# VectorE's dot products of expert rows take the normalised x from SBUF instead of PSUM

## The chip, the cores and the metric

One Trainium2 chip, of which the kernel uses one core. The core has a matrix engine (TensorE; PE in the profile), three engines for element-wise work (VectorE, or DVE; ScalarE, or ACT; GpSimd, or POOL), a sync engine that issues transfers (SP), sixteen DMA engines, an on-chip memory of 128 partitions (SBUF) and eight accumulation banks (PSUM). The metric is the device time of one execution in microseconds, as the median of several runs.

## What is computed

One transformer layer on 256 tokens of width 2048: a mixer of three kinds of attention, a feed-forward part that picks experts for each token, a gated projection, and norms between them. The change lies in the feed-forward part, which for every token picks 8 x 16 = 128 of 16,384 experts. Each expert has one row of `u` and one of `v`, both of 2048 numbers:

```
def tok_fn(args):
    xc, ec, gc = args                 # 128 tokens, their 128 experts, the gates
    act = gelu(einsum('td,tkd->tk', xc, u[ec]))
    return einsum('tk,tkd->td', gc * act, v[ec])
```

`xc` is the hidden state after its norm. The first `einsum` is what the change touches: for every token and each of its 128 experts, the dot product of x with the expert's row of `u`.

## The kernel before

The 256 tokens are two tiles of 128, one token on each partition. Eight heads and two tiles make sixteen steps; in each step every token has 16 experts of one head. Steps 0 to 7 belong to tile 0, steps 8 to 15 to tile 1.

A row fetch is one indirect DMA issued by GpSimd (L797): it reads one expert index per partition from the small SBUF tile `expert` and brings a row of 8 KB to each partition, 1 MB in all, into one of eight ring buffers (`early_rows`, `rows`; step 0 has a ring of four). VectorE takes the rows in order (L1695): one `scalar_tensor_tensor` multiplies the row by x, writes the products over the row, and its accumulator gives the dot. It signals `eaten`, and GpSimd, which runs up to eight rows ahead, waits for that signal before it overwrites a ring buffer.

x as VectorE reads it there lies in PSUM. ScalarE copies the normalised tile `xn` from SBUF, where the norm has put it, to four banks of PSUM: `copy_first_x` (L1134) for tile 0 before the first step, `copy_x(1)` (L1213) for tile 1 behind its work for step 3. The semaphore `x_copied` tells VectorE (L1759, L1769).

From step 4 on, one of the 16 rows of a step, row 8, is not VectorE's. GpSimd fetches it into a buffer of its own (L762), multiplies it by `xn` in four pieces of 512 columns (`side_product`, L772), and ScalarE sums the products (`side_dot`). The pieces for one step are made while the rows of the next are fetched, ahead of fetches 3 to 6.

Between the dots of a step VectorE chooses the experts of the next step: after dots 0 to 5 it finds the best keys (L1609, a MAX8, is the first of these), pairs them and takes the best pairs. GpSimd then unpacks the choice and names the experts: behind fetch 13 `unpack` (L720 to L726), behind fetch 14 `look_up` (L731), behind fetch 15 `name_experts` (L739 to L749). These are small operations on SBUF tiles, each of which waits for the one before by a semaphore.

GpSimd runs its list in order, so everything it does in a step stands in one row: 15 row fetches, the side row's fetch, four side products, and the naming of the next experts. VectorE's dots, its choosing and the coefficients of the step before (L1678, L1681) stand in one row too.

After the sixteen steps, the rows of `v` are used in another way: GpSimd gathers a part of each (L849), VectorE adds these with a scale to the hidden state (L1797) and splits the dense part of `v` into two terms (L1811, L1807), and TensorE multiplies (L2339, L2346). The gated projection comes last; there VectorE splits its weights (L1855) and applies the gate (L1846, L1848), and GpSimd multiplies by the last norm's gain (L889).

Of the kernel before, what the change touches and what calls it, by code (L numbers as in the profile page):

```python
# [27 lines left out]
TT = SEQ // P  # L28
# [145 lines left out]
def build(nc, x, p, ln_mix, w_in, cmp_wk, cmp_wv, cmp_pos, out_norm, w_out, rel_bias, ln_ffn,  # L174
          peer_keys, peer_u, ln_ple, ple_gate, ple_proj, ln_final, table, xt, gmix_in, v_gathered, v_dense, wq_packed, win_packed, out):
    fp32, f32r, i32, u32 = mybir.dt.float32, mybir.dt.float32r, mybir.dt.int32, mybir.dt.uint32
    ALU, ACT, AX = mybir.AluOpType, mybir.ActivationFunctionType, mybir.AxisListType
# [5 lines left out]
    def at(name, offset, shape, dt=fp32):  # L183
        return nc.alloc_sbuf_tensor_at(name, shape, dt, offset=base + offset)
# [14 lines left out]
    xn = at("xn", 16 * KB, [P, TT, D])  # L199
# [139 lines left out]
    banks = nc.alloc_psum_tensor("banks", [P, 8, 512], fp32)  # L339
    bank = [banks[:, b, :] for b in range(8)]  # L340

    X_BANKS = [(4, 8), (0, 4)]
    iotap = bank[2][:, 0:NKEYS]
    v_blocks = [slice(sum(VCOLS[:b]), sum(VCOLS[:b + 1])) for b in range(VBLK)]
    xps = [banks[:, a:b, :].rearrange("p b c -> p (b c)") for a, b in X_BANKS]
    rsmall = nc.dram_tensor("bias_of_heads", (1, NH * RLEN), fp32, kind="Internal").ap()
    rdram = nc.dram_tensor("bias_by_distance", (P, NH * RLEN), fp32, kind="Internal").ap()

# [2 lines left out]
    def sem(name):  # L351
        return nc.alloc_semaphore(name)
# [14 lines left out]
    norm_done = {n: sem(f"{n}_normed") for n in norms}  # L367
# [26 lines left out]
    kt_mm, kt_sb, sc_mm, sc_sb = sem("keys_transposed"), sem("keys_copied"), sem("key_scores"), sem("key_scores_copied")  # L394
    routed, gate_exp = sem("expert_rows"), sem("gate_exp")
    first_queries, first_sb, first_sc = sem("first_tile_queries"), sem("first_tile_queries_copied"), sem("first_tile_scores")
    s1_ready, s1_read, chosen, unpacked = sem("step_scores"), sem("step_scores_read"), sem("experts_chosen"), sem("choices_unpacked")
    pick_step, nbest_ready, x_copied = sem("pick_step"), sem("nbest_ready"), sem("x_in_psum")
    fetched = [sem(f"rows_fetched{r}") for r in range(GRING)]
    eaten = sem("rows_used")  # L400
    side_landed, side_made, side_dotted = sem("side_row_landed"), sem("side_products"), sem("side_dots")
# [102 lines left out]
    with block:  # L504
# [388 lines left out]
        def _(act):  # L893
# [233 lines left out]
                act.copy(s1[:, :, :], scores[:, bass.ds(s, 1), :, :].rearrange("p o c k -> p (o c) k"))\  # L1127
                    .then_inc(s1_ready, 1)

            def copy_x(tt):  # L1130

                act.copy(xps[tt][:, :], xn[:, tt, :]).then_inc(x_copied, 1)

            def copy_first_x():  # L1134
                act.wait_ge(kt_sb, 4)
                act.wait_ge(norm_done["ffn"], 1 + 4)
                copy_x(0)

            def side_dot(s, b, row):

                act.wait_ge(side_made, 4 * (s - SIDE_FROM + 1))
                act.activation(row[:, :], row[:, :], ACT.Copy, accum_out=dots[b][:, SIDE:SIDE + 1]).then_inc(side_dotted, 1)
# [20 lines left out]
            def first_tile_scores(g):  # L1163
                act.wait_ge(first_sc, g + 1)
                act.activation(s1[:, :, :], bank[2 + g][:, 0:2 * NKEYS].rearrange("p (c k) -> p c k", c=2),
                               ACT.Copy, scale=rstd[:, 0:1]).then_inc(s1_ready, 1)

            def second_tile_queries(g):
                act.wait_ge(mm_done["wq"], WQ_PER * (g + 1))
                act.copy(qt[:, g, :, P:SEQ], bank[3 - g][:, 0:2 * P].rearrange("p (u t) -> p u t", u=2))\  # L1170
                    .then_inc(evac["wq"], 1)

            first_tile_queries(0)
            first_tile_scores(0)
            copy_first_x()
            second_tile_queries(0)
            take_scores(0)
            route_exp(0, 0, True)
# [27 lines left out]
            for n in range(8):  # L1206
                act.wait_ge(pp_mm, n + 1)
                tt, cb = n // 4, n % 4
                act.copy(pp_made[:, tt, cb * 512:(cb + 1) * 512], bank[n % 2][:, :]).then_inc(pp_sb, 1)
            gelu(1, 1)  # L1210
            act.wait_ge(pp_sb, 8)
            act.wait_ge(norm_done["ffn"], 1 + 4 * TT)
            copy_x(1)  # L1213
            act.wait_ge(x_copied, TT)

            def take_spread(tt, q, m):

# [142 lines left out]
        def _(dve):  # L1360
# [241 lines left out]
            def best_keys(s, peeled):  # L1602

                dve.wait_ge(s1_ready, s + 1)
                if not peeled:
                    dve.wait_ge(unpacked, 2 * s)
                dve.nop(nofuse=True)
                for c in range(2):
                    st.did(dve.max(top[:, c, 0:8], s1[:, c, :]))  # L1609

            def next_keys():

                st.wait_apart()
                for c in range(2):
                    dve.max_index(topi[:, c, 0:8], top[:, c, 0:8], s1[:, c, :]).then_inc(s1_read, 1)
                    dve.match_replace(s2[:, c, :], top[:, c, 0:8], s1[:, c, :], TAKEN).then_inc(s1_read, 1)

            def all_keys(s):

                dve.wait_ge(s1_read, 4 * (s + 1))  # L1620
                dve.nop(nofuse=True)
                for c in range(2):
                    st.did(dve.max(top[:, c, 8:16], s2[:, c, :]))

            def pairs_of_keys():

                st.wait_apart()
                for c in range(2):
                    st.did(dve.max_index(topi[:, c, 8:16], top[:, c, 8:16], s2[:, c, :]))
                st.did(dve.tensor_tensor(cand[:, :, :], top[:, 0, :, None].broadcast_to([P, TOPK, TOPK]),  # L1630
                                         top[:, 1, None, :].broadcast_to([P, TOPK, TOPK]), ALU.add))
# [4 lines left out]
            def best_pairs(s, peeled):  # L1636

                st.wait_apart()
                if not peeled:
                    dve.wait_ge(gate_exp, s)  # L1640
                    dve.nop(nofuse=True)
                st.did(dve.max(best[:, 0:8], c1))

            def next_pairs():

                st.wait_apart()
                st.did(dve.max_index(bestj[:, 0:8], best[:, 0:8], c1))
                st.did(dve.match_replace(c2, best[:, 0:8], c1, TAKEN))
                st.wait_apart()
                st.did(dve.max(best[:, 8:16], c2))  # L1650

            def all_pairs():

                st.wait_apart()
                st.did(dve.max_index(bestj[:, 8:16], best[:, 8:16], c2))
# [19 lines left out]
            def coefficients(s, b):  # L1675

                dve.wait_ge(gate_exp, s + 1)
                st.did(dve.reciprocal(gsum[b][:, :], gsum[b][:, :]))  # L1678
                st.wait()
                dve.wait_ge(gelu_ready, s + 1)  # L1680
                dve.scalar_tensor_tensor(out=slot_coef[:, bass.ds(s * TOPK, TOPK)], in0=gel[b][:, :],  # L1681
                                         scalar=gsum[b][:, :], in1=gexp[b][:, :], op0=ALU.mult, op1=ALU.mult)\
                    .then_inc(coef_ready, 1)

            def peer_step(turn, b, tt, first=False, last=False, ring=late_rows):

                s = 2 * turn + b
                side = not isinstance(s, int) or s >= SIDE_FROM
                for k in range(TOPK):
                    if side and k == SIDE:  # L1690
                        continue
                    before = s + SIDE_FROM if side and k % GRING == SIDE % GRING else s * (TOPK // GRING) + k // GRING
                    dve.wait_ge(fetched[k % GRING], (before + 1) * 16)
                    r = ring[k % GRING]
                    dve.scalar_tensor_tensor(out=r[:, :], in0=r[:, :], scalar=1.0, in1=xps[tt][:, :], op0=ALU.mult,  # L1695
                                             op1=ALU.mult, accum_out=dots[b][:, k:k + 1]).then_inc(eaten, 1)
                    if k == 4 and not first:
                        coefficients(s - 1, 1 - b)
                    if not last:
                        if k == 0:  # L1700
                            best_keys(s + 1, False)
                        if k == 1:
                            next_keys()
                            all_keys(s + 1)
                        if k == 2:
                            pairs_of_keys()
                            best_pairs(s + 1, False)
                        if k == 3:
                            next_pairs()
                        if k == 4:  # L1710
                            all_pairs()
                        if k == 5:
                            split_pairs(s + 1)
# [42 lines left out]
            all_pairs()  # L1756
            split_pairs(0)
            name_first_experts()
            dve.wait_ge(x_copied, 1)  # L1759
            peer_step(0, 0, 0, first=True, ring=step0_rows)  # L1760
            peer_step(0, 1, 0, ring=early_rows)
            peer_step(1, 0, 0, ring=early_rows)
            peer_step(1, 1, 0, ring=early_rows)
            with dve.Fori(2, HALF) as i:
# [1 line left out]
                for b in range(2):  # L1766
                    peer_step(i, b, 0, ring=early_rows)
            st.leave(HALF - 2)
            dve.wait_ge(x_copied, TT)  # L1769
            with dve.Fori(HALF, PAIRS - 1) as i:  # L1770
                st.enter(i - HALF, 2 * STEP_WORK)
                for b in range(2):
# [54 lines left out]
            for n, blk in enumerate(T_BLOCKS):  # L1827
                for j in range(2):
                    for u in range(2):
# [3 lines left out]
                                                 scalar=gaint[:, 1, k:k + 1], in1=xthi[:, k, :].bitcast(fp32),  # L1833
                                                 op0=ALU.mult, op1=ALU.subtract).then_inc(tr_lo["ple"], 1)
# [613 lines left out]
```

## Time and profile before

| what | value |
|---|---|
| median of 3 runs | 1771.32 us (1768.53 to 1779.34) |
| the profiled execution | 1779.1 us, of which span 1777.3 us |
| VectorE busy | 1466.0 us, 82% |
| TensorE busy | 1265.5 us, 71% |
| GpSimd busy | 873.6 us, 49% |
| ScalarE busy | 808.6 us, 45% |
| DMA | 577.12 MB, mean 325 GB/s |

The profile is of one execution; the median is over separate runs. Busy shares are means over stages that differ: TensorE is busy before and after the sixteen steps and nearly idle in them, GpSimd the other way about. A group of instructions is given by its line in the kernel, its engine and operation, output and input tiles; after the bar stand its busy time, the mean of one, and the idle time ahead of them with what ended it.

### The profile page before, as it was taken

The page shows a single profiled execution, that of the slowest core. Times are in us where ns is not written, and L with a number is a line of the kernel's source. Part 1 is how long each engine was busy: PE and PEld are TensorE (multiplying, and loading weights), DVE is VectorE, ACT ScalarE, POOL GpSimd, SP SyncE. Part 2 cuts the span into 40 slices and gives each one's busy share as a digit, 9 for nine tenths or more (in the row PEclk, how much of TensorE's full clock was granted, in tenths as well). Part 3 has the DMA queues.
Part 4 walks back from the last instruction along what each step waited for, and adds up shares of the span by engine and source line. Part 5 has one row for each costly group of instructions (what it writes and reads, how often), then busy time and mean ns, then how long its engine had stood idle before and what let it go on. Part 6 is the DMA issues. An engine that isn't in the chain of part 4 may idle for free.

```text
span 1777.3 us, 22600 instructions
## 1 busy us (share of the span) xinstructions
PE 1265.5 (71%) x7003; PEld 1129.7 (64%) x7003; DVE 1466.0 (82%) x1984; ACT 808.6 (45%) x1403; POOL 873.6 (49%) x872
## 2 busy tenths in 40 slices
PE   9999999999992460000122222399999999999997
PEld 9899998989982430000111122289999999999887
DVE  6636666754578998999999999889999999999856
ACT  6324446644210121111777777684444444444654
POOL 1100000000154546666766677488888888888303
PEclk9999999999996685555555555599999999999999
DMA  9954444367899999999999999819999999999953
GB/s 303 332 196 147 143 143 143 121 235 263 317 372 422 417 404 423 413 409 422 421 421 416 414 414 422 360 50 383 378 381 376 383 376 378 379 373 382 349 192 117
DMA packets 120101, 577.12 MB, mean 325 GB/s; under 512 B 14596, under 2 KB 29269, under 8 KB 78688
## 3 DMA queue, kind: packets, MB, share of 16 engines
q0 software_dynamic: 58544, 367.16, 51.1%
q1 hardware_dynamic: 61488, 209.10, 32.9%
q8 instruction: 37, 0.61, 0.1%
q14 instruction: 32, 0.26, 0.0%
HBM read 571.99 MB, written 7.36 MB: 326 GB/s over the span
## 4 chain that ended last, share of the span: by engine, by line
PE 59%; DVE 12%; DMA 11%; issue 10%; POOL 5%; ACT 1%; SPq 1%; DVEq 0%; POOLq 0%; ACTq 0%
PE banks L2339 17%; PE banks L2346 9%; PE banks L1929 7%; DVE rows L1695 6%; DMA rows<-peer_u_dram,expert 6%; PE banks L1985 6%; PE banks L2008 5%; PE banks L2230 4%; DMA early_rows<-peer_u_dram,expert 3%; PE banks L1987 3%; PE banks L2312 2%; POOL rows L797 2%; PE banks L1949 1%; DVE early_rows L1695 1%; POOL pick L739 1%
## 5 line engine op out<-in xcount | busy, mean ns | idle before, releaser
L1695 DVE SCALAR_TENSOR_TENSOR rows<-rows,banks 128x2048 f32<-128x2048 f32 x206 | 466.2, 2281 | 39.2 <-DMA rows<-peer_u_dram,expert 38.5
L849 POOL DMA_INDIRECT vrow<-peer_v_gathered_dram,vidx x224 | 342.6, 1529 | 73.1 <-issue 44.9
L797 POOL DMA_INDIRECT rows<-peer_u_dram,expert x206 | 197.7, 960 | 340.1 <-DVE expert L1732 154.2
L2312 PE MATMUL banks<-hots 128*128 128x128 f32 x512 | 103.0, 370 | 233.8 <-ACT hots L1239 229.5
L2312 PEld LDWEIGHTS banks<-hots 128*128 128x128 f32 x512 | 90.2, 266 | 246.8 <-issue 177.8
L1797 DVE SCALAR_TENSOR_TENSOR hres<-vrow,slot_coef,hres 128x704 f32<-128x704 f32 x224 | 211.9, 946 | 4.5 <-DMA vrow<-peer_v_gathered_dram,vidx 4.2
L1811 DVE TENSOR_TENSOR vlo<-vraw,vhi 128x1344 fp32r<-128x1344 f32 x128 | 198.8, 1553 | 2.2 <-ACT vhi L1287 1.7
L913 ACT CAST whi<-raw 128x2048 fp32r<-128x2048 f32 x77 | 146.8, 1906 | 116.0 <-PE banks L1929 67.3
L2339 PE MATMUL banks<-vhi,chi 128*128 128x448 f32 x762 | 179.2, 370 | 2.9 <-ACT vhi L1287 2.9
L2339 PE MATMUL banks<-vhi,clo 128*128 128x448 f32 x762 | 179.0, 370 | 0.0
L2346 PE MATMUL banks<-vlo,chi 128*128 128x448 f32 x762 | 178.6, 369 | 0.0
L1287 ACT CAST vhi<-vraw 128x1344 fp32r<-128x1344 f32 x128 | 168.6, 1317 | 5.7 <-DMA vraw<-peer_v_dense_dram 5.5
L1282 ACT CAST chi<-spread 128x256 fp32r (+1 forms) x128 | 52.0, 407 | 258.8 <-PE banks L2346 252.5
L1985 PE MATMUL banks<-xt,whi 128*128 128x512 f32 x448 | 160.5, 401 | 0.0
L2339 PEld LDWEIGHTS banks<-vhi,chi 128*128 128x128 f32 x762 | 143.7, 189 | 17.6 <-issue 3.1
L2339 PEld LDWEIGHTS banks<-vhi,clo 128*128 128x128 f32 x762 | 143.9, 189 | 14.6
L2346 PEld LDWEIGHTS banks<-vlo,chi 128*128 128x128 f32 x762 | 143.7, 189 | 14.6
L1442 DVE TENSOR_TENSOR wlo<-raw,whi 128x2048 fp32r<-128x2048 f32 x45 | 107.1, 2381 | 45.3 <-ACT whi L913 44.7
L2297 PE MATMUL banks<-ident,slot_idx 128*128 128x128 f32 x4 | 1.4, 448 | 189.8 <-DVE slot_coef L1681 189.8
L1987 PE MATMUL banks<-xt,wlo 128*128 128x256 f32 x448 | 125.4, 280 | 0.0
L2297 PEld LDWEIGHTS banks<-ident,slot_idx 128*128 128x128 f32 x4 | 0.6, 203 | 191.0 <-DVE slot_coef L1681 191.0
L1929 PE MATMUL banks<-whi,xt 128*128 128x512 f32 x384 | 120.3, 391 | 0.5 <-issue 0.5
(301 smaller groups left out, 2761.7 us busy)
## 6 DMA issues: line engine op xcount, KB each, us to landing
vraw<-peer_v_dense_dram SPq DMA_DIRECT2D x128, 672.0 KB
raw<-w_in_packed_dram SPq DMA_DIRECT2D x42, 1024.0 KB, 4.8
raw<-w_out_dram SPq DMA_DIRECT2D x16, 1024.0 KB, 5.4
raw<-ple_gate_dram SPq DMA_DIRECT2D x16, 1024.0 KB, 5.5
wqraw<-peer_wq_packed_dram SPq DMA_DIRECT2D x12, 1024.0 KB, 9.6
wq_ahead<-peer_wq_packed_dram SPq DMA_DIRECT2D x4, 1024.0 KB, 6.3
vrow<-peer_v_gathered_dram,vidx POOLq DMA_INDIRECT x224
rows<-peer_u_dram,expert POOLq DMA_INDIRECT x208, 16.7
```

The source lines that it names most:

```text
L797: pool.indirect_dma_start(dst[:, :], None, peer_u[0], bass.IndirectOffsetOnAxis(ap=expert[b][:, k:k + 1], axis=0))\
L849: pool.indirect_dma_start(vrow[j][:, :], None, v_gathered, bass.IndirectOffsetOnAxis(ap=idx[:, j % TT, j // TT:j // TT + 1], axis=0))\
L1287: act.copy(vhi[r % 2][:, :], vraw[r % VRING][:, :]).then_inc(vhi_ready, 1)
L1695: dve.scalar_tensor_tensor(out=r[:, :], in0=r[:, :], scalar=1.0, in1=xps[tt][:, :], op0=ALU.mult, op1=ALU.mult, accum_out=dots[b][:, k:k + ...
L1797: dve.scalar_tensor_tensor(out=hres[:, tt, 0:VGATH], in0=vrow[n % VROWS][:, :], scalar=slot_coef[:, bass.ds(VBODY * i + r + tt * SLOTS, 1) ...
L1811: dve.tensor_tensor(vlo[r % VRING][:, :], vraw[r % VRING][:, :], vhi[r % 2][:, :].bitcast(fp32), ALU.subtract).then_inc(vlo_ready, 1)
L1929: last = pe.matmul(dst, a, b, start=kk == 0 and n == 0, stop=kk == KT - 1 and n == 2)
L1985: pe.matmul(acc.rearrange("p (a t) -> p a t", a=2), hi[:, k, :], xt2[:, :, k, :], start=k == 0, stop=False, skip_group_check=True)
L1987: last = pe.matmul(acc[:, 0:SEQ], lo[:, k, :], xthi[:, k, :], start=False, stop=k == KT - 1, skip_group_check=True)
L2312: last = pe.matmul(bank[SPREAD_BANK[m]][:, a * P:(a + 1) * P], hot2[tt][m][:, a, :], hot1[tt][m][:, a, :], start=True, stop=True)
L2339: last = pe.matmul(dst, x[:, tt, :], vhi[r % 2][:, cols], start=first and x is chi[0], stop=False, skip_group_check=True)
L2346: last = pe.matmul(dst, chi[r % 2][:, tt, :], vlo[r % VRING][:, cols], start=False, stop=False, skip_group_check=True)
```

## The change

The dots take `xn[:, tt, :]` in SBUF as their second input, in place of `xps[tt]` in PSUM. The two copies to PSUM and the semaphore are gone; VectorE's wait for it ahead of the first step becomes a wait for the norm's own pieces, and the wait ahead of the second tile falls away.

```diff
-    X_BANKS = [(4, 8), (0, 4)]
-    xps = [banks[:, a:b, :].rearrange("p b c -> p (b c)") for a, b in X_BANKS]
...
-    pick_step, nbest_ready, x_copied = sem("pick_step"), sem("nbest_ready"), sem("x_in_psum")
+    pick_step, nbest_ready = sem("pick_step"), sem("nbest_ready")
...
-            def copy_x(tt):
-
-                act.copy(xps[tt][:, :], xn[:, tt, :]).then_inc(x_copied, 1)
-
-            def copy_first_x():
-                act.wait_ge(kt_sb, 4)
-                act.wait_ge(norm_done["ffn"], 1 + 4)
-                copy_x(0)
...
-            copy_first_x()
...
-            act.wait_ge(norm_done["ffn"], 1 + 4 * TT)
-            copy_x(1)
-            act.wait_ge(x_copied, TT)
...
-                    dve.scalar_tensor_tensor(out=r[:, :], in0=r[:, :], scalar=1.0, in1=xps[tt][:, :], op0=ALU.mult,
+                    dve.scalar_tensor_tensor(out=r[:, :], in0=r[:, :], scalar=1.0, in1=xn[:, tt, :], op0=ALU.mult,
...
-            dve.wait_ge(x_copied, 1)
+            dve.wait_ge(norm_done["ffn"], 1 + 4 * TT)
...
-            dve.wait_ge(x_copied, TT)
```

## Rows read from the trace of the kernel before

**Rows 1.** The page, busy time, share of the span and instructions of each engine.
```profile
PE 1265.5 (71%) x7003; PEld 1129.7 (64%) x7003; DVE 1466.0 (82%) x1984; ACT 808.6 (45%) x1403; POOL 873.6 (49%) x872
```
**Rows 2.** Windows: stretch, length, busy time (count) by engine, PEclk, DMA share, GB/s.
```profile
706.00:1068.30 362.30, 48.59 (x187) 41.46 (x187) 349.14 (x534) 186.55 (x439) 243.23 (x304) 0.50 1.01 416
898.47:939.14 40.67, 8.29 (x32) 7.12 (x32) 39.56 (x60) 28.70 (x70) 27.42 (x34) 0.50 1.01 420
```
**Rows 3.** Timeline, VectorE: start, duration, line, operation; first MAX8 of steps, and dots.
```profile
477.63 0.48 DVE L1609 MAX8 top<-s 128x8 f32<-128x128 f32 x2
...
706.01 0.48 DVE L1609 MAX8 top<-s 128x8 f32<-128x128 f32 x2
...
926.79 2.28 DVE L1695 SCALAR_TENSOR_TENSOR rows<-rows,banks 128x2048 f32<-128x2048 f32 x1
...
929.00 2.28 DVE L1695 SCALAR_TENSOR_TENSOR rows<-rows,banks 128x2048 f32<-128x2048 f32 x1
...
1068.27 0.48 DVE L1609 MAX8 top<-s 128x8 f32<-128x128 f32 x2
```
**Rows 4.** Timeline, GpSimd, one step: fetches; in brackets the idle time before.
```profile
903.44 0.97 POOL L797 DMA_INDIRECT rows<-peer_u_dram,expert  x1 [0.16 <-issue]
...
915.03 0.94 POOL L797 DMA_INDIRECT rows<-peer_u_dram,expert  x1 [0.83 <-DVE rows L1695]
...
918.68 0.94 POOL L797 DMA_INDIRECT rows<-peer_u_dram,expert  x1 [1.48 <-DVE rows L1695]
922.20 0.94 POOL L797 DMA_INDIRECT rows<-peer_u_dram,expert  x1 [2.58 <-DVE rows L1695]
925.28 0.94 POOL L797 DMA_INDIRECT rows<-peer_u_dram,expert  x1 [2.14 <-DVE bidx L1661]
```
**Rows 5.** ScalarE's copies of x by their line; the first dot in the timeline.
```profile
L1132 ACT COPY banks<-xn x2: 1859/1864/1869, 459.2 to 662.4; 128x2048 f32<-128x2048 f32 x2
...
475.42 2.29 DVE L1695 SCALAR_TENSOR_TENSOR rows<-rows,banks 128x2048 f32<-128x2048 f32 x1 [6.67 <-DMA rows<-peer_u_dram,expert]
```
**Rows 6.** VectorE's groups by form: busy us, mean ns of one, idle before.
```profile
L1695 DVE SCALAR_TENSOR_TENSOR rows<-rows,banks 128x2048 f32<-128x2048 f32 x206 | 466.2, 2281 | 39.2 <-DMA rows<-peer_u_dram,expert 38.5
L1695 DVE SCALAR_TENSOR_TENSOR early_rows<-early_rows,banks 128x2048 f32<-128x2048 f32 x38 | 86.1, 2281 | 4.4 <-DMA early_rows<-peer_u_dram,expert 4.4
...
L1592 DVE TENSOR_TENSOR hres<-hres,banks 128x512 f32<-128x512 f32 x8 | 5.5, 681 | 7.5 <-PE banks L1949 7.5
...
L1394 DVE TENSOR_TENSOR xpart<-xsq 128x512 f32<-128x512 f32 x4 | 2.5, 684 | 0.0
```
**Rows 7.** Last stage: two lines (ns min/median/max), then the timeline of VectorE.
```profile
L889 POOL TENSOR_TENSOR xn<-hres,gain x7: 1291/1749/3346, 1744.8 to 1762.1; 128x512 f32<-128x512 f32 x7
...
L1855 DVE TENSOR_TENSOR wlo<-raw,whi x15: 2283/2292/3379, 1680.6 to 1757.3; 128x2048 fp32r<-128x2048 f32 x15
...
1745.17 3.04 DVE L1855 TENSOR_TENSOR wlo<-raw,whi 128x2048 fp32r<-128x2048 f32 x1 [3.15 <-ACT whi L913]
1748.13 1.78 DVE L1846 TENSOR_TENSOR sig<-sig,pp 128x512 f32<-128x512 f32 x1
```
**Rows 8.** Timeline of the stage of value rows, VectorE and GpSimd.
```profile
1449.39 1.55 DVE L1811 TENSOR_TENSOR vlo<-vraw,vhi 128x1344 fp32r<-128x1344 f32 x1
1449.77 2.00 POOL L849 DMA_INDIRECT vrow<-peer_v_gathered_dram,vidx  x1 [0.30 <-issue]
...
1450.86 0.94 DVE L1797 SCALAR_TENSOR_TENSOR hres<-vrow,slot_coef,hres 128x704 f32<-128x704 f32 x1
...
1451.90 0.43 DVE L1807 TENSOR_TENSOR clo<-spread,chi 128x256 fp32r<-128x256 f32 x1
1452.07 1.07 POOL L849 DMA_INDIRECT vrow<-peer_v_gathered_dram,vidx  x1 [0.30 <-DVE hres L1797]
```
**Rows 9.** GpSimd's gathers of value rows, as a group of the page.
```profile
L849 POOL DMA_INDIRECT vrow<-peer_v_gathered_dram,vidx x224 | 342.6, 1529 | 73.1 <-issue 44.9 <-DVE hres L1797 28.2
```
**Rows 10.** GpSimd's side products, as a group by form.
```profile
L772 POOL TENSOR_TENSOR side_row<-side_row,xn 128x512 f32<-128x512 f32 x40 | 51.1, 1281 | 4.3 <-DMA side_row<-peer_u_dram,expert 3.6
```

## The prediction, made before the change was run

> **What bounds the kernel now.** I read the page first, for the engines' shares: VectorE is busy for 82% of the span, the most of all [rows 1]. But the change touches one stage only, the sixteen steps of expert rows, so I went to the windows table for that stage. From 706.0 to 1068.3 us, nine whole steps, VectorE works 349.1 of 362.3 us (96%), GpSimd 243.2 us (67%), TensorE hardly, and the DMA engines are full at 416 GB/s [rows 2]. Two things are at their limit together, VectorE and the stream of rows, and GpSimd, which issues that stream, is third with some room. A reader should see that nothing in this stage has much slack: whatever delays VectorE, or delays GpSimd by more than its room, sets the time.
>
> The length of a step is read from the first MAX8 of each step, in the timeline of VectorE: step 0 has it at 477.63, step 5 at 706.01, step 14 at 1068.27 [rows 3]. So steps 0 to 4 take 228.4 us, and steps 5 to 14 take 362.3 / 9 = 40.25 us each. A dot that follows another starts 2.21 us after it (926.79, 929.00) [rows 3]. A step with a side row has 15 dots (33.2 us) and, from 38.8 us busy (349.1 / 9), some 5.6 us of choosing the next experts.
>
> GpSimd's room: between 898.47 and 939.14, one step of 40.67 us, it is busy for 27.42 us [rows 2]. In that step it waits four times for a dot or a choice of VectorE, for 0.83, 1.48, 2.58 and 2.14 us; an issue that waits for nothing still has 0.30 us ahead of it, so the real waiting is 7.03 - 1.20 = 5.8 us [rows 4]. Its own way through a step is then 40.67 - 5.8 = 34.8 us.
>
> **The change, part by part.** *Removed:* two ACT copies of 1.86 us and their waits [rows 5]. Nobody in the trace waits for them, and the first dot was held for 6.67 us by its row's DMA, not by the copy [rows 5]. I cost this at nothing: the cover is the landing of the first row; without it at most one 1.9 us copy would be gained. The new wait, on the last piece of the norm, is on work that VectorE did itself before choosing the first experts, so it is satisfied when it is reached. Taking x off the eight banks frees nothing that waits: TensorE is mostly idle in the stage.
>
> *The dot itself.* 206 + 38 = 244 dots of 2281 ns take one input from PSUM now [rows 6]. What a dot with both inputs in SBUF takes isn't in the trace; the nearest pair is a 128x512 add: 681 ns with one input in PSUM, 684 ns with both in SBUF [rows 6]. The larger SBUF-only op of 128x2048 has 2283 ns at its shortest [rows 7]. So the dot alone keeps its length, within 2 to 3 ns, 0.7 us in all. The Trainium skill, VectorE: DVE Perf Modes, section on the TRN2 errata, gives 58 cycles of fixed cost for SBUF to SBUF and 120 from PSUM; by it a dot would lose 62 cycles, an estimate of 65 ns, 16 us in all. The two 128x512 rows disagree with it, and rows decide.
>
> *What the second SBUF input does to GpSimd and back.* This is the part with a price, and two later stages of this trace, where VectorE already runs such instructions beside GpSimd, show it.
>
> First, GpSimd's fetches. In the stage of value rows VectorE runs a subtraction with two SBUF inputs from 1449.39 for 1.55 us, to 1450.94. A gather issued at 1449.77 takes 2.00 us, to 1451.77, that is 0.83 us past VectorE's end. Another, issued at 1452.07 inside a VectorE op that ends at 1452.33, ends at 1453.14, 0.81 us past [rows 8]. An issue that starts inside such an op doesn't get on until that op is over. The mean there is 1529 ns [rows 9], against 0.97 us for one beside the present dots [rows 4]. VectorE isn't slowed by it: its next op, begun 0.08 us before the first one ended, keeps 0.94 us [rows 8].
>
> Second, GpSimd's own products. In the last stage a product of 128x512, alone 1291 ns, takes up to 3346 ns [rows 7], and VectorE's subtractions, alone 2283 ns, up to 3379. The single rows show turns being taken: VectorE's op of 1745.17 lasts 3.04 us because a GpSimd product was under way; the next VectorE op, a 128x512 one that should be 0.68 us, lasts 1.78 [rows 7]. Each engine waits for the other's whole instruction. The Trainium skill, SBUF — State Buffer, Who interferes with whom, says the same: VectorE instructions with two SBUF inputs contend with GpSimd instructions that read SBUF, and the second to issue blocks until the first is done. The trace agrees, with the rows just named.
>
> Now every dot is of this kind, and a dot is longer than all of those. A step of GpSimd has 16 fetches (15 rows and a side row, each reading its indices), four side products of 128x512, and about 11 stretches of choosing experts, each behind a wait of its own. Two prices follow for a dot of 2.21 us:
> - Behind a fetch: it gets on when the dot ends, takes 0.83 us, and the next issue comes 0.30 us later, inside the next dot: 2.21 - 0.83 - 0.30 = 1.08 us lost to GpSimd for this dot.
> - Behind a long GpSimd op: VectorE waits for it, starts its dot as it ends, and GpSimd's next op (0.16 us later [rows 4]) stands through the whole dot: 2.21 - 0.16 = 2.05 us lost.
>
> A dot while GpSimd needs nothing would cost nothing, but with 5.8 us of room there is little such time. So a step takes GpSimd's way of 34.8 us plus 15 losses: 51.0 us if all are of the small kind, 65.6 us if all of the large. GpSimd's items are about half fetches (16 of 31), so I take half each: 7.5 x 1.08 + 7.5 x 2.05 = 23.5, a step of 58.3 us. VectorE's own total, 38.8 us plus at most 27.42 - 16 x 0.97 = 11.9 us in which long GpSimd ops hold it, is 50.7, under that. So GpSimd becomes the engine that sets the end. VectorE then waits for rows, because the issue of each comes late, and the DMA engines fall below their 416 GB/s. Queued behind a blocked fetch are all of GpSimd's later fetches and the choice for the next step; who waits is the dots, ACT's side dot, and, after the last step, everything.
>
> The sum. Steps 5 to 14: 10 x (58.3 - 40.25) = 180. Steps 0 to 3 have no side work: GpSimd's way is 34.8 less four products with their gaps (4 x 1.28, as [rows 10] has them, and 4 x 0.16) = 29.1 with one row in place of the side row; 16 dots in the proportion of 16 fetches to 11 stretches, 9.5 x 1.08 + 6.5 x 2.05 = 23.6, give 52.7. Four of these and one of 58.3 are 269 against 228.4: 41 more. Step 15 chooses nothing; I add the four side products that now hold VectorE, 5.1. Together 226 us. The profiled execution's 1779.1 us (span 1777.3) lies 8 above the median of 1771.3; on the median the sum gives 1998.
>
> **The rivals.**
> - *Only one side pays* (chance 0.10). If fetches alone are held and long ops slip past, each dot costs 1.08: 10 x 10.8 + 8 in the first five steps = 116 us, 1887. If VectorE alone pays, 50.7 - 40.25 = 10.4 a step, 104 and some 25 in the first five: about 1900. For it: fetches read few indices, and the value stage's VectorE ops aren't slowed at all. Against: [rows 7] show both sides waiting.
> - *More than turns* (0.06). Every dot costs GpSimd its whole 2.21 us, as the fetches start late in the gap: 34.8 + 33.2 = 68.0 a step, 278 + 98 + 5 more: about 2150. For it: with the ring of rows drained, dots start at odd moments. Against: a fetch under way isn't stopped.
> - *Hidden* (0.04). GpSimd's 5.8 us of room takes up the waits: 1771. This decides only where a dot costs it under 5.8 / 15 = 0.39 us, and the gather of [rows 8] that started early in its VectorE op lost over 1 us to a shorter op.
> - *Shorter dots, no collision* (0.02), the other side. Between 512 and 2048 elements the SBUF-only ops grow by (2283 - 684) / 1536 = 1.04 ns an element, so 2281 - 2132 = some 150 ns of a dot are fixed; if SBUF halved that, 244 x 75 ns = 18 us would go where rows keep up: 1753. Against: the 128x512 pair shows no such difference, rows come at 416 GB/s already, and it needs the collisions to be absent. The page's 65 ns named above would be of this kind.
>
> **How the numbers follow.** The forecast, both sides taking turns, has 0.78; its own bounds are all small losses, 1887, and all large, 10 x 25.3 + 85 + 5 = 343, that is 2114. The range from 1885 to 2105 holds it nearly whole and the one-sided case too; outside are the other three and the tails. A measurement of this kernel tells about 1% from no change. Slower by more than that has 0.78 + 0.10 + 0.06 = 0.94, within it 0.04, faster 0.02.
>
> **What would show it.** In the changed kernel's profile: the dot's shortest duration stays at 2.27 to 2.30 us, but its mean grows, with some past 3.3 us (a held dot); the fetch on L797 goes from 0.96 us to a mean of 1.7 or more; the side product from 1.28 to 2.5 or more; MAX8 rows of consecutive steps lie 51 to 66 us apart; GB/s in the stage falls to about 290 (416 x 40.25 / 58.3); VectorE's waits on rows grow. The stages after it keep their lengths. Wrong would be: fetches at 0.96 us as now (no collision), dots longer at their shortest, or steps under 45 us.

## The result

The changed kernel takes 2012.2 us (2008.9 to 2012.8) against 1771.4: slower by a factor of 1.135, with a 95% interval of 1.132 to 1.137. Forecast were 1998 us and a range of 1885 to 2105.

The spans of the two profiled executions are 2011.0 and 1777.3 us, so 233.7 us have to be found. The first view is the page of the kernel after: busy time by engine, then the DMA engines' share and rate in 40 slices.

```profile
PE 1265.4 (63%) x7003; PEld 1128.5 (56%) x7003; DVE 1526.6 (76%) x1984; ACT 806.4 (40%) x1401; POOL 1210.5 (60%) x872
...
DMA  8934443688887878787777787864699999999953
GB/s 296 352 132 147 147 147 126 212 291 323 328 327 304 352 307 318 300 311 288 283 278 285 269 324 292 322 248 194 230 388 379 379 380 377 378 383 368 396 193 125
```

Against [rows 1], TensorE and ScalarE work as long as before. VectorE has 60.6 us more, GpSimd 336.9 us more, with the same number of instructions on both. In the slices of the sixteen steps the DMA engines are no longer full.

The timeline of VectorE shows the first MAX8 of steps 5 and 14 after:

```profile
759.18 0.48 DVE L1594 MAX8 top<-s 128x8 f32<-128x128 f32 x2
...
1277.80 0.47 DVE L1594 MAX8 top<-s 128x8 f32<-128x128 f32 x2
```

And the windows table has what lies between them (length, busy time by engine as in [rows 2], PEclk, DMA share, GB/s):

```profile
759.20:1277.80 518.60, 50.65 (x195) 43.23 (x195) 390.37 (x534) 189.73 (x442) 450.35 (x307) 0.50 0.76 292
```

Nine steps took 362.3 us [rows 2, 3] and take 518.6: 57.6 us each in place of 40.25, which over steps 5 to 14 is 174 us. Steps 0 to 4 (step 0 now begins at 478.0) last 281 us against 228, 53 more. That leaves 7 us for step 15 and all that follows it. GpSimd is busy for 450.4 us of the stretch, 87%; rows arrive at 292 GB/s where it was 416.

Where VectorE's time goes is read from the groups of its dots (busy us, mean ns, idle before) and from GpSimd's fetches, side products and the longest operations of naming, all of the kernel after:

```profile
L1680 DVE SCALAR_TENSOR_TENSOR rows<-rows,xn 128x2048 f32<-128x2048 f32 x206 | 516.6, 2530 | 164.2 <-DMA rows<-peer_u_dram,expert 163.6
L1680 DVE SCALAR_TENSOR_TENSOR early_rows<-early_rows,xn 128x2048 f32<-128x2048 f32 x38 | 98.7, 2614 | 47.8 <-DMA early_rows<-peer_u_dram,expert 47.8
...
L795 POOL DMA_INDIRECT rows<-peer_u_dram,expert x206 | 351.2, 1705 | 268.0 <-DVE expert L1717 154.2 <-issue 42.4 <-DVE rows L1680 35.5
L770 POOL TENSOR_TENSOR side_row<-side_row,xn 128x512 f32<-128x512 f32 x40 | 53.2, 1332 | 0.7
L724 POOL TENSOR_SCALAR pick<-pick 128x512 f32<-128x512 f32 x15 | 48.6, 3243 | 2.4 <-POOL pick L721 2.4
L721 POOL TENSOR_TENSOR pick<-bidxf,iota 128x512 f32<-128x512 f32 x15 | 37.1, 2473 | 1.2
L719 POOL CAST topf<-topi 128x32 f32<-128x32 uint32 x15 | 27.8, 1853 | 0.0
```

The fetches and the last of these operations (then at L721) in the kernel before:

```profile
L797 POOL DMA_INDIRECT rows<-peer_u_dram,expert x206 | 197.7, 960 | 340.1 <-DVE expert L1732 154.2 <-DVE rows L1695 101.0 <-DVE bidx L1661 30.6
L721 POOL CAST topf<-topi 128x32 f32<-128x32 uint32 x15 | 3.2, 212 | 0.0
```

Two numbers account for nearly all of it. The 244 dots take 615.3 us against 552.3 [rows 6]: 63 us in which VectorE is held. And VectorE sits idle for 211.4 us until a row has landed, against 42.9 in the same rows of before: 168 us more. Together 231 us. So the smaller part is VectorE being blocked; the larger is rows that come late, because GpSimd, which issues them, is blocked. A copy of 128x32 on GpSimd (L719) that took 0.21 us in the trace of before takes 1.85; what was added is waiting for dots.

That GpSimd's list now sets the step is read from its waits, over the nine steps. Before, it waited for VectorE to free a ring buffer or to choose (us in total, times, longest; the two largest):

```profile
POOL rows L797 <- DVE rows L1695: 40.9, 29, 2.6
POOL rows L797 <- DVE bidx L1661: 19.2, 9, 2.1
```

In the kernel after, no wait of GpSimd for VectorE is left in the nine steps (the 35.5 us in its group above lie outside them).

### The profile page after: what moved, and what is told of

It is laid out like the page before. It is cut to its first block and busy times, and to the rows that moved or that the text cites. A ratio compares the mean times of both kernels' runs of the same rounds, so it can differ in the third digit from the quotient of the medians.

```text
span 2011.0 us, 22596 instructions
## 1 busy us (share of the span) xinstructions
PE 1265.4 (63%) x7003; PEld 1128.5 (56%) x7003; DVE 1526.6 (76%) x1984; ACT 806.4 (40%) x1401; POOL 1210.5 (60%) x872
## 5 line engine op out<-in xcount | busy, mean ns | idle before, releaser
L1680 DVE SCALAR_TENSOR_TENSOR rows<-rows,xn 128x2048 f32<-128x2048 f32 x206 | 516.6, 2530 | 164.2 <-DMA rows<-peer_u_dram,expert 163.6
L795 POOL DMA_INDIRECT rows<-peer_u_dram,expert x206 | 351.2, 1705 | 268.0 <-DVE expert L1717 154.2
L847 POOL DMA_INDIRECT vrow<-peer_v_gathered_dram,vidx x224 | 336.7, 1503 | 73.2 <-issue 41.0
L697 POOL TENSOR_TENSOR pr<-pr 128x256 f32<-128x256 f32 (+2 forms) x5 | 5.4, 1077 | 221.6 <-ACT pr L1010 221.3
L1680 DVE SCALAR_TENSOR_TENSOR early_rows<-early_rows,xn 128x2048 f32<-128x2048 f32 x38 | 98.7, 2614 | 47.8 <-DMA early_rows<-peer_u_dram,expert 47.8
```

Of the source, the lines that this page charges most:

```text
L795: pool.indirect_dma_start(dst[:, :], None, peer_u[0], bass.IndirectOffsetOnAxis(ap=expert[b][:, k:k + 1], axis=0))\
L847: pool.indirect_dma_start(vrow[j][:, :], None, v_gathered, bass.IndirectOffsetOnAxis(ap=idx[:, j % TT, j // TT:j // TT + 1], axis=0))\
```

## The experiments

**The reading by itself.** The copies of x to PSUM and their semaphore were kept, and only the input of the dot was changed.

```diff
-                    dve.scalar_tensor_tensor(out=r[:, :], in0=r[:, :], scalar=1.0, in1=xps[tt][:, :], op0=ALU.mult,
+                    dve.scalar_tensor_tensor(out=r[:, :], in0=r[:, :], scalar=1.0, in1=xn[:, tt, :], op0=ALU.mult,
```

> The kernel before with its copies of x to PSUM and their semaphore, but the dot reads x from SBUF. Theory (all of the loss is the second SBUF input; the copies and their waits cost nothing): 2012 us, within 8 of the changed kernel. Rival (a part of the loss or a gain comes from the copies and waits that were left out): off by more than 10 us.

Measured: 2006.9 us, a ratio of 1.130 to before (1.125 to 1.136), 5 us from the changed kernel; the two intervals overlap. All of the loss that can be told apart is the input; the copies and their waits cost nothing that shows.

**Only in half of the steps.** x for tile 0 from PSUM, for tile 1 from SBUF.

```diff
-                    ... in1=xps[tt][:, :], ...
+                    ... in1=xps[0][:, :] if tt == 0 else xn[:, 1, :], ...
```

> The dot reads x from PSUM in steps 0 to 7 and from SBUF in steps 8 to 15. Theory (each step pays for itself): steps 5 to 7 at 40.25 us, steps 8 to 14 at 57.6, step 15 8 us longer: 7 x 17.4 + 8 = 130 us over before, 1901 (1890 to 1912). Rival (the loss builds up over steps, or comes from the start of the stage): more than 20 us away from that, or steps 8 to 14 under 54 us.

Measured: 1903.4 us (ratio 1.073, 1.068 to 1.079), 1901 expected. Two windows of this kernel, steps 6 and 7, then steps 8 to 13:

```profile
744.60:825.20 80.60, 0.00 (x0) 0.00 (x0) 77.58 (x119) 11.36 (x18) 54.77 (x68) 0.50 1.00 413
825.20:1171.40 346.20, 50.65 (x195) 43.23 (x195) 259.42 (x357) 172.73 (x415) 301.58 (x204) 0.50 0.75 292
```

40.3 us a step and 57.7 us a step within one execution. The price is paid step by step, from the first step with both inputs in SBUF.

**The inputs exchanged.** The kernel before, x from PSUM as the first input, the row from SBUF as the second.

```diff
-                    ... in0=r[:, :], scalar=1.0, in1=xps[tt][:, :], ...
+                    ... in0=xps[tt][:, :], scalar=1.0, in1=r[:, :], ...
```

> The kernel before, with the two inputs of the dot exchanged: x from PSUM is the first, the row from SBUF the second. Theory (a dot collides with GpSimd only if both its inputs are in SBUF): as before, 1771 us, dots of 2.28 us with none over 2.4, steps of 40.25 us. Rival (it collides whenever its second input is in SBUF, wherever the first is): as the changed kernel, about 2012 us, fetches at a mean of 1.7 us.

Measured: 1772.6 us, ratio 1.0008 (0.998 to 1.003). The line of its dots (ns min/median/max, first and last start):

```profile
L1695 DVE SCALAR_TENSOR_TENSOR rows<-banks,rows x206: 2270/2287/2293, 475.4 to 1142.6; 128x2048 f32<-128x2048 f32 x103
```

No dot is longer than 2293 ns, the 38 of the first steps included. What collides is not an input in second place that lies in SBUF, but two inputs that both do.

**GpSimd's work taken away, part by part.** Three kernels from the changed one: without the side products, without the naming, without both; and, as a measure, the kernel before without both.

```diff
-                        if before is not None and k in PIECES_AT:
-                            side_product(s - 1, before[0], before[1], PIECES_AT.index(k))
...
-                act.wait_ge(side_made, 4 * (s - SIDE_FROM + 1))
+                act.wait_ge(side_landed, 16 * (s - SIDE_FROM + 1))
```

> The changed kernel without GpSimd's side products (ScalarE sums the bare row; the eighth dot of steps 4 to 15 is not x times the row). Theory (GpSimd sets the step: its own way plus a loss for each dot): its way falls from 34.8 to 29.1 us and the four turns with it; 15 dots, 9 behind fetches at 1.08 and 6 behind long operations at 2.05, give 22: a step of 51 us, 1935 (1915 to 1960). Rival (VectorE alone pays, for the time in which it is held): 5.1 us a step, 1950; and VectorE would have no waits for rows.

```diff
-                pool.tensor_copy(bidxf[:, :, :], bidx[:, :, :]).then_inc(unpacked, 1)
+                pool.tensor_copy(pick[:, 0, 0:2, :], bidx[:, :, :]).then_inc(unpacked, 1)
...
-                ps.did(pool.tensor_tensor(pick[:, :, :, :], bidxf[:, :, :, None].broadcast_to([P, 2, TOPK, TOPK]),
-                                          iota[:, None, None, 0:TOPK].broadcast_to([P, 2, TOPK, TOPK]), ALU.subtract))
...
-                for w in (8, 4, 2):
-                    ps.did(pool.tensor_tensor(pick[:, :, :, 0:w], pick[:, :, :, 0:w], pick[:, :, :, w:2 * w], ALU.add))
...
-            PICK_STEPS = 11
+            PICK_STEPS = 2
```

> The changed kernel without GpSimd's naming of experts: of its 14 operations a step five small copies stay, and every step fetches the experts of step 0. Theory (turns): GpSimd's way 34.8 - 7.3 = 27.5 us, some 22 turns instead of 31, 15 dots with 11 at 1.08 and 4 at 2.05 give 20: a step of 47.5, 1860 (1830 to 1890). Rival (fetches pay most): about 1.08 a dot stays whatever is left out, and GpSimd's other way shortens only by 7: steps over 50, 1900 or more.

> The changed kernel without side products and without naming (both left out as in the two kernels before): GpSimd only issues fetches and makes five small copies. Theory (turns): its way is 21.7 us, with 15 x 1.08 it is 38 us, below the 40.25 at which rows arrive, so the waits are hidden although each fetch still takes about 1.7 us or more: steps of 40 to 42, 1775 (1765 to 1805). Rival (the wait of a fetch is itself the price, since rows are issued late): 16 x 0.75 us more a step, 52 us, 1950.

> The kernel before without side products and without naming, as a measure for the kernel of fetches alone. Every theory: rows arrive at 416 GB/s and VectorE works 38.8 us a step, so steps stay at 39 to 40.3 and the time at 1755 to 1772; fetches at 0.95 us.

Measured: 1960.2, 1877.8, 1819.4 and 1765.0 us, ratios to before of 1.107 (1.104 to 1.110), 1.061 (1.051 to 1.070), 1.028 (1.018 to 1.037) and 0.997 (0.993 to 1.000). One row of the windows table each, over nine steps, in that order:

```profile
755.70:1239.00 483.30, 50.66 (x195) 43.24 (x195) 361.99 (x532) 188.21 (x442) 376.02 (x271) 0.50 0.79 313
```
```profile
715.30:1149.80 434.50, 50.64 (x195) 43.23 (x195) 384.83 (x532) 189.59 (x442) 382.61 (x226) 0.50 0.92 349
```
```profile
715.50:1104.30 388.80, 50.67 (x195) 43.26 (x195) 351.30 (x534) 184.21 (x438) 333.74 (x190) 0.50 0.95 389
```
```profile
701.50:1061.20 359.70, 48.58 (x187) 41.46 (x187) 348.38 (x532) 182.51 (x435) 143.22 (x189) 0.50 1.01 422
```

| what GpSimd does (x in SBUF except in the measure) | step, us | above the measure |
|---|---|---|
| fetches and five small copies, x in PSUM (the measure) | 40.0 | |
| the same, x in SBUF | 43.2 | 3.2 |
| with the side products | 48.3 | 8.3 |
| with the naming, no products | 53.7 | 13.7 |
| all (the changed kernel) | 57.6 | 17.6 |

(The kernel before, with all of GpSimd's work, takes 40.25 us, so the measure serves for every row.) The naming costs most, 9.3 us of the step when it is taken away, the products 3.9, and what is left for the fetches and copies is 3.2. These aren't collisions alone. Of the 9.3 us, 7.3 are the naming's own time, as the expectation has it, which shows once GpSimd sets the step. And the 3.2 is what shows of a larger loss: GpSimd's way in that kernel is 15.9 us of work (143.2 / 9) and 6.1 of gaps ((388.8 - 333.7) / 9), 22.0 in all, so 18 of the 21.2 us by which the dots lengthen it fall into time it had to spare.

Without the naming the time and the step are what the turns would give (1860 and 47.5; 1877.8 and 48.3 measured) and under the rival's. The measure came out as expected. The expectation for the fetches alone was wrong: the wait for a dot was to be hidden under the rows' arrival, in steps of 40 to 42 us, and 1819 us lies outside its 1765 to 1805. It isn't the rival either, which gave 52 us a step. The line of the dots of that kernel, then three of its fetches in the timeline, the dot that meets them, and the group of one of its copies over the nine steps:

```profile
L1660 DVE SCALAR_TENSOR_TENSOR rows<-rows,xn x206: 2271/2287/2389, 475.5 to 1186.4; 128x2048 f32<-128x2048 f32 x103
```
```profile
890.39 2.38 POOL L777 DMA_INDIRECT rows<-peer_u_dram,expert  x1 [0.30 <-issue]
893.07 0.94 POOL L777 DMA_INDIRECT rows<-peer_u_dram,expert  x1 [0.30 <-issue]
894.31 2.29 POOL L777 DMA_INDIRECT rows<-peer_u_dram,expert  x1 [0.30 <-issue]
...
893.51 2.27 DVE L1660 SCALAR_TENSOR_TENSOR rows<-rows,xn 128x2048 f32<-128x2048 f32 x1
...
L719 POOL CAST topf<-topi 128x32 f32<-128x32 uint32 x9 | 20.4, 2265 | 0.0
```

No dot is held any more: the longest of the 206 is 2389 ns. VectorE isn't touched by a fetch: the dot of 893.51 starts while the fetch of 893.07 runs, and both keep their lengths. But the next fetch, which starts 0.80 us into that dot, ends 0.82 us after it and so stands for some 1.4 us; GpSimd is busy for 333.7 us of 388.8 where the measure has 143.2. The small copies stand too, and hold no dot: L719 takes 2265 ns where it takes 213 in the measure. By their groups the five copies have about 6.7 of the 21.2 us lost in a step, the fetches the rest.

Without the side products 1960.2 us lies just past the upper edge of what was expected, with steps of 53.7 us for 51, and nearer to the rival's 1950. The time doesn't tell the two apart, but the waits do: the rival had VectorE waiting for no rows, and the group of its dots there shows 165 us of it.

```profile
L1676 DVE SCALAR_TENSOR_TENSOR rows<-rows,xn 128x2048 f32<-128x2048 f32 x206 | 487.6, 2389 | 165.3 <-DMA rows<-peer_u_dram,expert 165.0
```

GpSimd waits in this kernel too, as it doesn't in the changed one. The two largest of its waits for VectorE over the nine steps:

```profile
POOL rows L793 <- DVE rows L1676: 20.9, 9, 2.6
POOL rows L793 <- DVE bidx L1642: 15.2, 7, 2.2
```

With two smaller ones these are 40.4 us in 18 waits; less 0.30 us for each, 3.9 us a step. So here each engine waits for the other in a part of every step, and the step isn't GpSimd's list alone.

**Fewer turns or shorter ones.** Two kernels tell what the unit of the price is. In the first the side row is multiplied in one piece of 2048 columns in place of four.

```diff
-            SIDE_AT, PIECES_AT = 10, (3, 4, 5, 6)
+            SIDE_AT, PIECES_AT = 10, (3,)
...
-                act.wait_ge(side_made, 4 * (s - SIDE_FROM + 1))
+                act.wait_ge(side_made, s - SIDE_FROM + 1)
```

> The changed kernel with the side row multiplied in one piece of 2048 columns ahead of fetch 3, in place of four of 512. Theory (what costs is the number of turns): three turns fewer a step, each worth 1 to 1.5 us (the loss of GpSimd per dot measured so far is 1.4 to 1.6): steps 54 to 55 us, 1970 to 1985. Rival (what costs is the time for which the pair is held): the product lasts some 5 us either way, steps stay at 57.6, 2005 to 2015.

Measured: 1985.7 us (ratio 1.119, 1.114 to 1.123; the changed kernel 1.135), steps of 55.7 us, both just outside what turns would give, and below the rival's. Most of the 1.9 us gained in a step isn't a matter of turns: the one piece takes 4.50 us where four take 5.1 [rows 10], and three gaps of 0.16 us between pieces go with them, together 1.1 us of GpSimd's own time. At most 0.8 us is left for three turns, which were to be worth 3 to 4.5. So the number of turns has little weight here, and its size isn't settled.

In the second each dot is two instructions of 1024 columns, and the same cut made in the kernel before is its measure.

```diff
-                    dve.scalar_tensor_tensor(out=r[:, :], in0=r[:, :], scalar=1.0, in1=xn[:, tt, :], op0=ALU.mult,
-                                             op1=ALU.mult, accum_out=dots[b][:, k:k + 1]).then_inc(eaten, 1)
+                    dve.scalar_tensor_tensor(out=r[:, 0:D // 2], in0=r[:, 0:D // 2], scalar=1.0, in1=xn[:, tt, 0:D // 2],
+                                             op0=ALU.mult, op1=ALU.mult, accum_out=half_dot[:, k % 8:k % 8 + 1])
+                    dve.scalar_tensor_tensor(out=r[:, D // 2:D], in0=r[:, D // 2:D], scalar=1.0, in1=xn[:, tt, D // 2:D],
+                                             op0=ALU.mult, op1=ALU.mult, accum_out=dots[b][:, k:k + 1]).then_inc(eaten, 1)
```

> The changed kernel with each dot made as two instructions of 1024 columns (the sums of the first halves are left out of the dot products). Theory (a blocked GpSimd instruction waits for the end of the VectorE instruction in flight): it waits half as long, so of the 23 us that GpSimd loses in a step some 10 to 13 go, while VectorE gains 15 x 0.2 us of work: steps of 47 to 52 us, 1890 to 1940. Rival (what counts is the total time of such VectorE work, however it is cut): steps as before or longer, by the added fixed cost, 57 to 61 us, 2010 or more.

> The kernel before (x in PSUM) with the same cut of each dot in two (the sums of the first halves are left out): the price of the cut alone. Both theories: VectorE's work in a step goes from 38.8 to about 42 us, above the 40.25 of the rows: steps of 42 to 43 us, 1800 (1790 to 1815); fetches keep 0.96 us.

Measured: 1929.2 us (ratio 1.088, 1.083 to 1.092) and 1778.3 us (1.002, 1.000 to 1.005). Groups of fetches and of the second halves, first of the kernel with x in SBUF, then of its measure:

```profile
L796 POOL DMA_INDIRECT rows<-peer_u_dram,expert x206 | 248.8, 1208 | 320.4 <-DVE expert L1720 154.1 <-DVE rows L1683 81.6 <-issue 30.8
```
```profile
L798 POOL DMA_INDIRECT rows<-peer_u_dram,expert x206 | 198.2, 962 | 342.7 <-DVE expert L1735 154.2 <-DVE rows L1698 105.8 <-DVE bidx L1662 31.8
...
L1698 DVE SCALAR_TENSOR_TENSOR rows<-rows,banks 128x1024 f32<-128x1024 f32 x206 | 250.3, 1215 | 0.0
```

The same products cut in two, more VectorE work in all, and the kernel is 83 us faster than the changed one. A fetch now takes 1208 ns in the mean against 1705: it waits for the end of the instruction in flight, and that is half as far away. The rival, for which the total counts, is out. Of the gain of 10 to 13 us expected in a step 5 came (52.4 against 57.6), and the time lies in its range, the step just above. Where the rest went is in GpSimd's waits for VectorE over nine steps of this kernel, the two largest again:

```profile
POOL rows L796 <- DVE rows L1683: 32.9, 21, 2.7
POOL rows L796 <- DVE bidx L1647: 19.1, 9, 2.3
```

With a smaller one they are 54.5 us in 33 waits; less 0.30 us for each, 5.0 us a step. The changed kernel has none. So GpSimd did lose some 10 us a step less to the dots (52.4 - 34.8 - 5.0 = 12.6 us for 57.6 - 34.8 = 22.8; an estimate, as its own way is taken from before), and half of that went into waiting for buffers and choices again. The cut alone is cheaper than expected, 40.8 us a step in place of 42 to 43.

**Who gets in first.** One row of the prediction failed, as the next section tells: the side product, forecast at 2.5 us or more, takes 1.33 in the mean, where it took 1.28 [rows 10]. The timeline of the kernel after, VectorE, then GpSimd:

```profile
1043.10 3.11 DVE L1680 SCALAR_TENSOR_TENSOR rows<-rows,xn 128x2048 f32<-128x2048 f32 x1 [8.32 <-DMA rows<-peer_u_dram,expert]
...
1046.55 3.97 DVE L1680 SCALAR_TENSOR_TENSOR rows<-rows,xn 128x2048 f32<-128x2048 f32 x1
...
1044.21 2.85 POOL L795 DMA_INDIRECT rows<-peer_u_dram,expert  x1 [0.16 <-issue]
1047.09 1.27 POOL L770 TENSOR_TENSOR side_row<-side_row,xn 128x512 f32<-128x512 f32 x1
```

The fetch gets on when the first dot ends (1046.21) and is done at 1047.06. The second dot begins at 1046.55, the product only at 1047.09; yet the product runs at once, and the dot ends 2.16 us after it (1050.52), as if it had not read a column before. To see whether the product slips in on the heels of the fetch, a small write and a wait were put between the two, for three of the four pieces.

```diff
+                else:
+                    pool.memset(drained[:, :], 0.0).then_inc(drain_step, 1)
+                    pool.wait_ge(drain_step, 3 * (s - SIDE_FROM) + n)
+                    pool.nop(nofuse=True)
                 cols = slice(n * PIECE, (n + 1) * PIECE)
```

> The changed kernel with a small GpSimd write of one column and a wait for it between a fetch and the second, third and fourth side product behind it; the first piece waits for its row as ever. Theory (a product queued straight behind a fetch is let in ahead of a dot that starts while the fetch still runs): with the wait a dot that is ready gets in first, so dots of 3.9 us and more in the product part of a step go down to 2.3 to 3.5, and the mean of the side product rises from 1.33 to over 2 us; the step keeps its 57.6 us within 4. Rival (the fetch itself holds the dot): dots of 3.9 us stay and the side product keeps 1.33.

Measured: 1995.0 us (ratio 1.124, 1.117 to 1.131), steps of 56.3 us. Groups of the side products and of the dots:

```profile
L775 POOL TENSOR_TENSOR side_row<-side_row,xn 128x512 f32<-128x512 f32 x40 | 79.0, 1974 | 4.8 <-POOL drained L771 0.5
...
L1685 DVE SCALAR_TENSOR_TENSOR rows<-rows,xn 128x2048 f32<-128x2048 f32 x206 | 505.0, 2466 | 162.9 <-DMA rows<-peer_u_dram,expert 161.1
```

About half of the products now stand for their turn (median 1279 ns, longest 3392; the mean of 1974 is just short of the 2 us expected), and dots of more than 3.8 us go from 12 to 1 (of 244). So it was the product behind the fetch, not the fetch, that held those dots.

The small write shows one thing more. Its line (ns min/median/max):

```profile
L771 POOL MEMSET drained<- x36: 95/118/123, 751.9 to 1356.2; 128x1 f32 x36
```

In the timeline 18 of the 36 lie wholly inside a dot, and the longest takes 123 ns: a GpSimd operation that writes to SBUF and reads nothing isn't held, while the copies above, small too but reading, are. The products behind those 18 take 1.9 us and more.

What let the product in isn't shown. The Trainium skill, GPSIMD Engine Reference, Instruction dispatch, states that GpSimd's cores go on to the next instruction as each of them finishes its share of the last; a product that reads before the fetch's row ends would fit that, but no run here shows single cores. The same skill, SBUF — State Buffer, Who interferes with whom, has whichever issues first take the shared ports and the other wait. Read with the starting times of the rows above, which are what a profile shows, that rule misleads: the dot of 1046.55 starts first and is the one that waits.

## Why the prediction was right

*The dot keeps its length.* The line of the kernel after (ns min/median/max):

```profile
L1680 DVE SCALAR_TENSOR_TENSOR rows<-rows,xn x206: 2269/2291/6502, 475.8 to 1378.5; 128x2048 f32<-128x2048 f32 x103
```

The shortest takes 2269 ns and the median 2291, where the mean was 2281 [rows 6]. No dot lost the 65 ns that would follow, by the estimate, from the fixed costs in the Trainium skill, VectorE: DVE Perf Modes, section on the TRN2 errata.

*GpSimd becomes the engine that sets the end, behind the dots it has to wait for.* Right, with the size: the step came out at 57.6 us for 58.3, GpSimd's own 34.8 us plus a loss of 1.52 us for each of 15 dots, where the sum had 1.57. Fetches have a mean of 1705 ns ("1.7 or more"), the rate is 292 GB/s ("about 290"), the steps lie between 53.8 and 62.6 us apart ("51 to 66"), VectorE's waits for rows grew fivefold. In the nine steps GpSimd waits for VectorE by no semaphore, as the sum assumed.

*The terms.* Steps 5 to 14: 174 us for 180. Steps 0 to 4: 53 for 41; the first one has a ring of four and takes 62.6 us, which the sum, with one figure for all four steps, had at 52.7. Step 15 with what follows: 7 for 5. The sum of 226 met 234 in the trace and 241 on the medians. (The lower bound of 1887 leaves out the 5 us of step 15 that the sum and the upper bound count; with them it is 1892, which changes nothing here.)

*What failed in it.* The two kinds of loss, 1.08 us behind a fetch and 2.05 behind a long operation, taken half and half, gave the right mean for a wrong reason, so that the step came out so close is partly luck. By the split the loss for a dot should be 1.08 us with fetches alone, 1.34 with the products added, 1.47 with the naming added and 1.57 with both. Worked out from the steps it is 1.41 (43.2 - 22.0, over 15), 1.39 (48.3 - 27.5), 1.38 (53.7 - 29.1 - 3.9, without what GpSimd waits for VectorE) and 1.52: nearly the same for every mixture tried. So the split explains little of it.

The small price assumed that a fetch always gets on at the end of one dot and the next reaches its wait 1.13 us into the following one. In the rows of the fetches alone VectorE chooses between its dots, a fetch that starts ahead of a dot (893.07) gets through in 0.94 us, and the one behind it starts 0.80 us into the dot and stands for the rest. The large price was to come behind a long GpSimd operation that holds VectorE; in that kernel a copy of 0.21 us loses 2.05 us (2265 ns for 213), and no dot is held.

*The side product* was to take 2.5 us or more and took 1.33. Its wait is real, but it falls on the fetch ahead of it, 2.85 us in the rows above, and the product goes in behind it ahead of the dot.

*The rivals.* That one side alone pays is out: with fetches alone no dot is held, but in the changed kernel VectorE is held for 63 us and waits 168 us more for rows. That every dot costs GpSimd its whole 2.21 us is out by the loss of 1.52. That the waits are hidden is out by the time; even with fetches and copies alone they are hidden only in part (43.2 us for 40.0). That dots would get shorter is out too, by their shortest durations. And that a collision could hang on which input is second, which the prediction left open, is out by the exchange.

## What to carry to other kernels

When VectorE and GpSimd work side by side, count for each VectorE instruction how many of its inputs lie in SBUF: one input in PSUM, in either place, kept the two engines apart here, and 3.7 us of copies bought 240 us. Price such a collision on the engine with the longer list, not on the one whose instruction changed: the dots were held for 63 us, the issue of their rows cost 168. Where both inputs must be in SBUF, shorter VectorE instructions lose less: 83 us here for dots in two halves. One larger GpSimd operation in place of four gained 27 us, most of it by its own shorter time.

## What the runs showed of the hardware that I had not expected

- A GpSimd operation queued right behind a fetch goes ahead of a VectorE instruction whose row begins earlier: the dot of 1046.55 was held by a product of 1047.09 and ended 2.16 us after it. With a wait in between, dots over 3.8 us went from 12 to 1.
- A fetch doesn't hold VectorE at all (longest of 206 dots 2389 ns), though VectorE holds a fetch: in the kernel after it takes 0.93 to 2.98 us.
- A GpSimd write that reads nothing (0.12 us) isn't held by a dot; a copy of 0.21 us is, and then takes up to 2.3 us, though it never held a dot itself.
- Cutting an instruction of 2048 columns in two costs little: 2 x 1214 ns for 2281, and nothing measurable of the kernel's time (ratio 1.000 to 1.005) while rows set the step.
